# The spatial gate's mixing matmuls two weight units later, and GpSimd's first transfers behind TensorE's first unit

**Trace summary.** One profiled execution on the slowest core, in us unless ns is written; L12 is line 12 of the kernel. 1 busy time (PEld: TensorE's weight loads), 2 busy tenths in 40 slices (PEclk: granted clock), 3 DMA queues, 4 the chain that ended last, 5 costly groups with the idle time before them and its releaser, 6 DMA issues.

```text
span 1734.7 us, 28581 instructions
## 1 busy us (share of the span) xinstructions
PE 1676.8 (97%) x9458; PEld 1455.0 (84%) x9458; DVE 1426.9 (82%) x1706; ACT 1175.8 (68%) x1481; POOL 139.7 (8%) x121
## 2 busy tenths in 40 slices
PE   7899999999989999999999999999999999999997
PEld 7889989999888998788788788788788788788785
DVE  6998766555699876898898997997997998998996
ACT  4676545444466654687786886886887887887784
POOL 1544000000053400000000000000000000000001
PEclk9999999999999999999999999999999999999998
DMA  9754656666565455598998998998998998998992
GB/s 295 199 176 146 200 154 191 185 183 189 143 151 171 146 172 183 191 377 331 337 382 325 339 376 334 337 370 312 361 376 308 361 376 306 367 375 304 370 375 104
DMA packets 316796, 471.68 MB, mean 272 GB/s; under 512 B 14688, under 2 KB 162176, under 8 KB 316688
## 3 DMA queue, kind: packets, MB, share of 16 engines
q1 hardware_dynamic: 314752, 464.58, 78.1%
q0 software_dynamic: 1936, 5.86, 1.4%
HBM read 468.94 MB, written 1.44 MB: 271 GB/s over the span
## 4 chain that ended last, share of the span: by engine, by line
PE 81%; DVE 8%; ACT 5%; issue 4%; DMA 1%; SPq 0%; ACTq 0%; DVEq 0%
PE bank L1116 25%; PE bank L1118 25%; PE bank L1117 25%; ACT whi L378 4%; DVE wlo L639 2%; DVE cacc L748 2%; PE bank L1368 2%; PE bank L1342 1%; DMA raw<-in_w_in_dram 1%; PE bank L1225 1%; PE bank L1245 0%; SPq L263 0%; DVE h L957 0%; PE bank L1213 0%; DVE root L670 0%
## 5 line engine op out<-in xcount | busy, mean ns | idle before, releaser
L639 DVE TENSOR_TENSOR wlo<-raw,whi 128x1024 fp32r<-128x1024 f32 x882 | 1063.5, 1228 | 188.1 <-ACT whi L378 169.4
L378 ACT ACTIVATE whi<-raw 128x1024 fp32r<-128x1024 f32 x882 | 917.4, 1058 | 287.7 <-PE bank L1118 272.8
L1116 PE MATMUL bank<-whi,br_ab 128*128 128x512 f32 x968 | 381.5, 394 | 0.0
L1118 PE MATMUL bank<-whi,br_ab 128*128 128x512 f32 x968 | 377.2, 390 | 0.0
L1117 PE MATMUL bank<-wlo,br_ab 128*128 128x512 f32 x968 | 376.6, 389 | 0.0
L1116 PE MATMUL bank<-x_hi,whi 128*128 128x256 f32 x1056 | 303.0, 287 | 8.3 <-ACT stat L426 4.8
L1117 PE MATMUL bank<-x_lo,whi 128*128 128x256 f32 x1056 | 299.7, 284 | 0.0
L1118 PE MATMUL bank<-x_hi,wlo 128*128 128x256 f32 x1056 | 299.5, 284 | 0.0
L1118 PEld LDWEIGHTS bank<-whi,br_ab 128*128 128x128 f32 x968 | 181.7, 188 | 38.5
L1116 PEld LDWEIGHTS bank<-x_hi,whi 128*128 128x128 f32 x1056 | 203.6, 193 | 11.9 <-issue 9.1
L1117 PEld LDWEIGHTS bank<-wlo,br_ab 128*128 128x128 f32 x968 | 182.0, 188 | 36.3
(11 more groups left out here) (211 smaller groups left out, 1452.1 us busy)
## 6 DMA issues: line engine op xcount, KB each, us to landing
raw<-in_moe_w_gate_dram SPq DMA_DIRECT2D x224, 512.0 KB, 5.4
raw<-in_moe_w_up_dram SPq DMA_DIRECT2D x224, 512.0 KB, 5.7
raw<-in_moe_w_down_dram SPq DMA_DIRECT2D x224, 512.0 KB, 5.1
raw<-in_w_in_dram SPq DMA_DIRECT2D x104, 512.0 KB, 4.0
raw<-in_ffn_w_gate_dram SPq DMA_DIRECT2D x22, 512.0 KB, 4.1
raw<-in_ffn_w_up_dram SPq DMA_DIRECT2D x22, 512.0 KB, 3.9
raw<-in_ffn_w_down_dram SPq DMA_DIRECT2D x22, 512.0 KB, 3.8
raw<-in_w_out_dram SPq DMA_DIRECT2D x16, 512.0 KB, 4.2
```

What stands on the lines that cost most here:

```text
L378: act.activation(whi[:, u % SPLIT, :], raw[:, u % RAW, :], ACT.Copy).then_inc(hi_made, 1)
L639: dve.tensor_tensor(wlo[:, u % SPLIT, :], raw[:, u % RAW, :], whi[:, u % SPLIT, :], ALU.subtract).then_inc(lo_made, 1)
L1116: pe.matmul(out_ap, a[0], b[0], start=first, stop=False)
L1118: return pe.matmul(out_ap, a[1], b[0], start=False, stop=last)
```

**Starting point.**

| | before |
|---|---|
| median of 3 runs (lowest to highest) | 1736.48 us (1735.68 to 1739.07) |
| profiled execution: its time, its span | 1736.46 us, 1734.7 us |
| TensorE matmuls (PE) busy | 1676.8 us, 97% |
| VectorE (DVE) busy | 1426.9 us, 82% |
| ScalarE (ACT) busy | 1175.8 us, 68% |
| GpSimd (POOL) busy | 139.7 us, 8% |
| PE in the chain of work that ended last | 81% |
| transfers of weights, each | 512 KB |
| GpSimd's transfers of the first 60 us | `rel_rows` 384 KB x1; gate parameters 256 KB x4; bias 128 KB x8; parameters 176 KB x1; relative positions 12 KB x1 |

**Reference program.**

```python
h = h + W_out(sum_k sigmoid(gate_k(xn)) * branch_k(xn))     # xn = rms_norm(h)
...
def sgu_branch(a, ws, bs, ln_g, ln_b, out_w):                # spatial gate
    a = gelu(a); u, v = a[..., :SGU_W], a[..., SGU_W:]
    v = layer_norm(v, ln_g, ln_b)
    ...
    w = jnp.where(mask[None], ws, jnp.zeros_like(ws))
    mixed = jnp.einsum("gts,bnsgc->bntgc", w, v) + bs.T[:, :, None]
    return (u * mixed.reshape(b, s, SGU_W)) @ out_w
...
def attn_branch(a, rel_table, out_w):                        # chunked attention
    scores = jnp.einsum("bnqhd,bnkhd->bnhqk", q, k_band) * (ATTN_HEAD_DIM ** -0.5)
    idx = jnp.clip(rel, REL_MIN, REL_MAX) - REL_MIN
    bias = rel_table.astype(jnp.float32)[:, idx]
    p = jax.nn.softmax(scores + add[None], axis=-1)          # add: the bias, masked
    ...
```

**Modification.** On TensorE the mixing matmuls follow unit 21 in place of unit 19, in both layers. VectorE takes their result up at u = 22 (was 19) and makes the low part of the gated product at 24 (was 21); ScalarE makes its high part at 23 (was 20). On GpSimd the write of the relative-position rows to DRAM, and so everything that GpSimd does after it, waits for the first read of TensorE's bank 0 (`a_read[0]`), which is ScalarE's tanh of unit 0. The bias is issued before the first convolution tap of GpSimd, not before its second, and in layer 1 it waits for layer 0's last scores.

```diff
--- before.py
+++ after.py
@@ -440,7 +440,7 @@
                         used(u)
                         for i in range(NT):
                             act.activation(v_att[:, i, :], bank[2 + i][:, :], ACT.Copy).then_inc(y_read[i], 1)
-                    if u == 20:
+                    if u == 23:
                         act.wait_ge(um_ready, layer + 1)
                         act.activation(sgu_hi, um, ACT.Copy).then_inc(um_hi, 1)
                     for b in range(3):
@@ -784,7 +784,7 @@
                                                          rms[:, i:i + 1], ALU.subtract, ALU.mult))
                             order.link(dve.tensor_tensor(v, v, ln_gb[:, 0, :], ALU.mult))
                             dve.tensor_tensor(v, v, ln_gb[:, 1, :], ALU.add).then_inc(vn_ready, 1)
-                    if u == 19:
+                    if u == 22:
 
                         dve.wait_ge(mix_made, layer + 1)
                         for g in range(4):
@@ -797,7 +797,7 @@
                                 order.mark(ins)
                         dve.wait_ge(y_read[1], y0 + 2)
                         dve.tensor_tensor(um, um, uT[:, :, :], ALU.mult).then_inc(um_ready, 1)
-                    if u == 21:
+                    if u == 24:
                         dve.wait_ge(um_hi, layer + 1)
                         dve.tensor_tensor(sgu_lo, um, sgu_hi, ALU.subtract).then_inc(um_lo, 1)
                     for hd in range(HEADS):
@@ -1252,7 +1252,7 @@
                     return pe.matmul(bank[5][:, n * T:(n + 1) * T], ones[:, :], tile_sum, start=True, stop=True)
 
                 def extras(u):
-                    if u == 19:
+                    if u == 21:
                         sgu_mix()
                     if u == 41:
                         channel_mean(0).then_inc(mean_made, 1)
@@ -1508,6 +1508,7 @@
             pool.wait_ge(rel_in, 16)
             order.mark(pool.tensor_copy(extv[:, 0:127], extv[:, 127:128].to_broadcast([L * HEADS, 127])))
             order.link(pool.tensor_copy(extv[:, 319:384], extv[:, 318:319].to_broadcast([L * HEADS, 65])))
+            pool.wait_ge(a_read[0], 1)
 
             pool.dma_start(scratch, extv[:, 0:384].unsqueeze(1).to_broadcast([L * HEADS, COPIES, 384]))\
                 .then_inc(rel_out, 16)
@@ -1522,6 +1523,8 @@
             def load_bias(layer):
 
                 pool.wait_ge(rel_out, 16)
+                if layer:
+                    pool.wait_ge(s_read, HEADS * layer)
                 rows = scratch[layer * HEADS:(layer + 1) * HEADS]
                 for p in range(0, P, COPIES):
                     pool.dma_start(bias_t[p:p + COPIES, :, :],
@@ -1542,9 +1545,8 @@
 
             def conv_taps(layer):
 
+                load_bias(layer)
                 for k in range(1, TAPS):
-                    if k == 2:
-                        load_bias(layer)
                     if k in (7, 12):
                         pool.wait_ge(tap_added, (TAPS - 1) * layer + k - 1)
                         if k == 7:
```

**Predicted.** The prediction took TensorE, busy for 97% of the span, to bound the kernel. It summed 4 us from the start plus 3.4 from the mixing matmuls, less about 0.4, to 7 us: 1729.5 us, range 1725 to 1733.5.

**Outcome.** About level: a run takes 0.27% less time than it did.

| | before | after |
|---|---|---|
| median (lowest to highest), 9 runs each | 1736.48 us (1735.47 to 1739.07) | 1731.87 us (1730.29 to 1734.82) |
| ratio after to before, 95% interval | | 0.9973 (0.9963 to 0.9983) |
| profiled execution: its time, its span | 1736.46 us, 1734.7 us | 1730.29 us, 1728.6 us |
| TensorE busy | 1676.8 us | 1674.5 us |
| VectorE busy | 1426.9 us | 1426.5 us |

The change made the kernel 4.6 us faster (0.27%). The profiled execution of after is the fastest of its nine runs, so its trace shows 6.1 us, more than the medians do.

The account below looks back on a forecast made before the run.

Parts of the forecast that it names:

- 4 us from the start: Start of the kernel: less waiting and partly regained clock, less 1.5 us given back, keep about 4 us.
- 3.4 us from the mixing matmuls: Mixing matmuls, both layers: a shorter TensorE wait for the layer norm, 1.7 us for each layer, 3.4 in all.
- Step 1: Start: without GpSimd's 1.4 MB, raw unit 5 lands near 18 to 19 us; wait falls by about 4 us.
- Step 2: Start: moved bytes and the 1 MB of bias compete with raw units 6 to 13; 1.5 us given back.
- Step 3: Mixing matmuls: TensorE waits about 3.6 us for unit 21 in place of 5.3, 1.7 us for each layer.
- Step 4: Behind the mixing matmuls: busy VectorE may turn a little of the gain into new waits, about 0.4 us.
- The rival: Raw units 7 to 13 starve, attention values wait 2 to 3 us per layer: 1740.5 us; chance of slower 0.04.

**Why the prediction landed in its range with two wrong steps.**

The forecast was 1729.5 us (1725 to 1733.5), 7 us faster: 4 us from the start and 3.4 us from the mixing matmuls. The kernel took 1731.87 us, 4.6 us faster, ratio 0.9973 (0.9963 to 0.9983). The direction was right and the time lies in the range, but neither term came out as told, and a third effect, which the forecast had not seen, carried much of the gain. That the number landed in the range was luck: both terms missed, and an effect that the forecast had priced nowhere put the sum back into its range.

**The main cause.** GpSimd issues the eight bias transfers (4.25 us) ahead of its first convolution tap, not behind it. Before, VectorE's three taps beside the issue took 2.38 us in place of 1.27 us; then the adds that had piled up behind it ran four in one piece of 6.58 us, and three taps beside them took 4.39 us in place of 2.3 us. With the issue out of the way and the adds spread out, VectorE's layer norm ends about 2.3 us earlier (in layer 1, counted from the gelu of unit 15), and TensorE waits that much less for it. The bias ahead of the first tap, in layer 1 alone and nothing else changed, was worth 2.0 us: 1734.43 us, ratio 0.9989 (0.998 to 0.9998), TensorE's wait 3.0 us in place of 5.3. How the 2.3 us divide between the issue and the row of adds stays open, since that run moved both. The later mixing matmuls then shorten that wait from 3.0 to 1.9 us in layer 1; layer 1's mixing part was 187.4 us before, 184.8 with GpSimd's part alone and 182.8 with both. That an add of GpSimd holds VectorE up fits the Trainium skill, "SBUF — State Buffer", section "Who interferes with whom": an instruction of VectorE with two inputs in SBUF contends with one of GpSimd that reads SBUF. The trace agrees: taps and splits have two such inputs, and three taps take 1.27 us without an add of GpSimd beside them, 2.30 us with one.

**Step 1: taking GpSimd's 1.4 MB out of the first 19 us lets raw unit 5 land near 18 to 19 us and removes about 4 us of waiting.** Right as far as it went. The unit landed at 17.25 us in place of 23.1, and the wait ahead of TensorE's third unit was gone.

**Step 2: of that, 1.5 us are given back to the bandwidth shared with the bias.** Here the forecast failed, in its size: all was given back, and 1.2 us more in the trace. A wait of 4.0 us, and a low clock behind it (0.66 from 45 to 50 us), stood ahead of TensorE's ninth unit, since raw unit 11 landed only at 41.1 us; the gelu of unit 15 came at 67.8 us, where it was 66.6 before. The forecast had named the 1 MB of bias as a rival for the engines, but had put 1.5 us on it without working it out, and without a lower rate. With the bias read in the stretch from 24 to 42 us the full DMA engines moved 243 GB/s, without it 308, so it cost about as much again in lost rate as in its bytes. With the bias put back behind the first tap the same start was 5.6 us faster than before, raw unit 11 was split at 34.5 us and not at 41.1 us, none of TensorE's first twenty units waited longer than 0.7 us, and the kernel took 1729.47 us, ratio 0.9962 (0.9949 to 0.9976), although it lost the gain in the layer norm. By the Trainium skill, "DMA: Bandwidth & Descriptors", section "Queues, rings and completion order", an SDMA engine takes turns between the queue rows that it has work for, a packet at a time; the trace agrees that GpSimd's transfers did not stand behind the weights: from 24 to 42 us its queue moved 2.32 MB at 57.1% of the engines' time, and the weights' queue 2.03 MB at 46.1%.

**Step 3: unit 21 is split only behind the layer norm, so TensorE waits 3.6 us in place of 5.3, worth 1.7 us in each layer.** The mechanism was right: the wait moved to unit 21 and did not vanish. But as a gain of its own it was wrong. The mixing matmuls moved alone gave 1737.4 us, ratio 1.0001 (0.9992 to 1.001), with a wait of 4.68 us in both layers: 0.7 us less than before, not 1.7 us. The forecast had ended the layer norm at 83.4 us and added one split of 1.2 us; that split took 2.28 us, with an add of GpSimd beside it. And the clock fell behind 4.7 us of idleness as it had behind 5.3, only under other matmuls. The move paid where the earlier norm had already cut the wait: 1734.38 us with GpSimd's part alone, ratio 0.9989 (0.998 to 0.9998), and 1731.87 us with both, ratio 0.9973 (0.9963 to 0.9983), where the intervals just touch. In the one trace of each, that gain lies in layer 1; layer 0's stretch behind unit 15 is 183.7 us without the move and 183.9 us with it. There the wait ahead of the mixing matmuls fell from 2.4 us to 0.7 us, now ahead of unit 21, and 3.1 us of new waits behind them took its place (step 4).

**Step 4: VectorE, busy 51.65 of 56 us behind the mixing matmuls, turns a little of the gain into new waits (0.4 us).** Right in kind, too small in size. In layer 0 TensorE waited 1.2 us for VectorE to read the mixing result, which it now does at unit 22, just ahead of the attention values that need the same banks, and 1.9 us in two waits for the softmax; VectorE was busy 55.11 of 56 us.

**The rival, that the bias starves raw units 7 to 13 and the start gains nothing, with 1740.5 us in all.** Its first half came true, at unit 11. Its second half, a wait of 2 to 3 us in each layer ahead of the attention values, came to 1.2 us in layer 0 and nothing in layer 1. The kernel was still faster, because the same early issue of the bias made the layer norm earlier.

The parts add up when they are kept apart: with the bias behind the first tap in layer 0, where raw units are short, and ahead of it in layer 1, where they are not, the rest of the change as it is, the kernel took 1726.86 us, ratio 0.9946 (0.9932 to 0.9959).

What stays open: how the 4.6 us of the medians divide between the layers, since only one execution of each kernel has a trace and the start of that trace differs by 1.8 us between two kernels that are alike there (67.8 and 69.6 us).

**What to carry to other kernels.**

A transfer taken out of the first microseconds has to go somewhere: follow the ring of raw buffers unit by unit behind its new place, and price small scattered reads by the rate that full DMA engines reach with them, not by their bytes. When a wait is for an engine's result, moving the waiting work later moves the wait; first look for what holds that engine up, here GpSimd's work beside VectorE's. A long issue of GpSimd, with a row of adds piled up behind it, cost VectorE more than the same adds spread out.

**What the runs showed of the hardware that was not expected.**

- Behind the same idle time of 1.92 us, at the same matmuls of layer 1, the granted clock stayed at 1.00 in one kernel and fell to 0.90 and 0.76 in two stretches of 5 us in another. Behind 3.0 us it was 0.84 and 0.82 in one kernel and 0.77 and 0.88 in another, and behind 4.7 and 5.3 us the lowest stretch of 5 us was at 0.50 to 0.64.
- One transfer of 512 KB took 19.25 us from issue to landing while eight transfers of 128 KB in pieces of 1 KB, and the last of GpSimd's others, ran beside it; the median of all weight transfers of the first 60 us was 7.6 us.
- An add of GpSimd (128x512, 1.3 us) lengthened VectorE's work beside it by about 1 us, at a split (1.21 to 2.31 us) as at a tap. Where it began 0.23 us behind a split it took 2.14 us itself, and the split stayed at 1.21 us.
- Beside GpSimd's issue of eight transfers (4.25 us), with no add running yet, three taps of VectorE took 2.38 us, and 1.27 us with GpSimd idle.
